# Order of the RMSNorm sums of squares: three sub-tiles interleaved, three PSUM banks open at once

## Chip, cores and metric

The kernel runs as one program on the 8 cores of one Trainium2 chip; each core works on its own slice of the frames and the cores exchange nothing. The metric is device time in microseconds (us) of the slowest core. TensorE is PE in the rows, VectorE DVE, ScalarE ACT, GpSimd POOL, SyncE SP.

## What is computed

The model is a two-layer trunk over frames of width 2048. Cut to what matters here:

```python
def rmsnorm(x, g):
    xf = x.astype(jnp.float32)
    r = lax.rsqrt(jnp.mean(xf * xf, axis=-1, keepdims=True) + EPS)
    return (xf * r).astype(x.dtype) * g

for i in range(2):                       # layer 0: gated conv, layer 1: causal pooling
    z = rmsnorm(x, mix_norm[i])
    y = conv_mixer(z) if i == 0 else pool_mixer(z)
    x = x + y
    z = rmsnorm(x, ffn_norm[i])
    x = x + (relu(z @ w1[i]) ** 2) @ w2[i]
return rmsnorm(x, final_norm)            # and the mixers' states
```

So there are five RMSNorms over all frames: before each mixer, before each MLP, and one at the end.

## The kernel before, in words

Each core has 2097 columns (frames with a halo, and sample frames), taken in two passes p = 0, 1 of T = 1049 columns (L590 to L601). Within a pass the activations x stay in SBUF in fp32, channels on the partitions: KC = 16 channel tiles m of 128, each with 1049 columns. The columns are cut into three sub-tiles s of 350, 350 and 349 columns, so that one matmul output fills part of one PSUM bank. X[m][s] is the tracked piece of x; Z[m][s] that of the bf16 input z of the matmuls.

Each pass calls load_pass (L320: DMA, PE transposes, copies by ACT and DVE in turn), norm(0), mixer_conv, norm(2), ffn(0), norm(1) in the mode "stats", mixer_pool, norm(3), ffn(1), norm(4) in the mode "final", store_pass (PE transposes, copies by ACT and DVE in turn, DMA). That is ten norms: six of mode "z", two "stats", two "final".

norm (L355) goes over the sub-tiles s. For each it takes one PSUM bank (next_bank, L256, hands out the 8 banks in turn). For m = 0 to 15 ACT squares x[m, s] into one of three buffers sq (NSQ = 3, L199) and PE multiplies that by a matrix of ones, which sums over the partitions and accumulates the 16 tiles in the bank (L361, L363). Then ACT takes the square root of the mean into rs (Sqrt, L365), DVE takes the reciprocal into rbuf (L367). In mode "z" DVE then makes the 16 tiles z = x * g * rbuf of this sub-tile (L373); in "final" it writes the same into x (L376); in "stats" nothing follows, and mixer_pool reads rbuf itself, for all columns of a channel tile at once (L472).

The order of the work is the order of the calls. Sched.op (L130) appends each instruction to the list of its engine; each engine runs its list strictly in that order (replay, L155), and waits come from who last wrote or read a buffer. So the list of PE holds all matmuls of one stage, then those of the norm behind it, then those of the next stage; ACT's and DVE's lists likewise.

The stages around a norm: mixer_conv ends with the output projection (L441), ffn with w2_group (L536). Both loop over m outside and s inside, and DVE adds each PSUM result to x[m, s] at once (tt, L451 and L548). The stage behind a norm begins with matmuls that each read all 16 Z[k][s] of one sub-tile (L410, L528): sub-tile 0, then 1, then 2, then the next output tile. Weights come in slabs by DMA into four buffers (load_slab, L299). ffn's first half also uses two buffers rt (rtb, L203) between ACT and DVE.

In the profile a line can be that of a helper: L277 is every ACT instruction, L294 every matmul, L289 every scalar_tensor_tensor (z among them), L285 every tensor_tensor, L297 every transpose, L367 the reciprocal.

Of the kernel before, what the change touches and what calls it, by code (L numbers as in the profile page):

```python
# [8 lines left out]
AF = mybir.ActivationFunctionType  # L9
# [5 lines left out]
EPS = 1e-6  # L15
# [150 lines left out]
def build_program(cfg):  # L166
    c = cfg
    D, DFF, KC, HC, HG, NG, PGC, T = c.D, c.DFF, c.KC, c.HC, c.HG, c.NG, c.PGC, c.T
    subs = c.subs
    NSUB = len(subs)  # L170
    nc = bass.Bass("TRN2", target_bir_lowering=False)

    def dram(name, shape, kind="ExternalInput"):
        return nc.dram_tensor(name, shape, F32, kind=kind).ap()
# [10 lines left out]
    out = dram("out", [c.NOUT, D], kind="ExternalOutput")  # L185

    with ExitStack() as es:
        def sb(name, shape, dt):
            return es.enter_context(nc.sbuf_tensor(name, shape, dt))

        x = sb("x", [128, KC, T], F32)
        z = sb("z", [128, KC, T], BF16)
# [5 lines left out]
        rbuf = sb("rbuf", [128, T], F32)  # L198
        NSQ = 3  # L199
        SUBW = max(n for _, n in subs)  # L200
        sq = [sb(f"sq{i}", [128, SUBW], BF16) for i in range(NSQ)]
        NRT = 2
        rtb = [sb(f"rt{i}", [128, SUBW], F32) for i in range(NRT)]  # L203
        rs = sb("rs", [128, SUBW], F32)
        cv_sb = sb("cv_sb", [128, NVEC * KC], F32)
        ident = sb("ident_sb", [128, 128], F32)
        ones = sb("ones", [128, 128], BF16)
# [8 lines left out]
        ps = es.enter_context(nc.psum_tensor("ps", [128, 8, 512], F32))  # L216

        S = Sched(nc, es)
# [4 lines left out]
        X = [[Res(f"x{m}_{s}") for s in range(NSUB)] for m in range(KC)]  # L223
# [14 lines left out]
        RB = [Res(f"rb{s}") for s in range(NSUB)]  # L238
        SQ = [Res(f"sq{i}") for i in range(NSQ)]
        RT = [Res(f"rt{i}") for i in range(NRT)]  # L240
        RS = Res("rs")
        BANK = [Res(f"bank{i}") for i in range(8)]
        CVEC = Res("cvec")
        IDENT = Res("ident")
        ONES = Res("ones")
# [8 lines left out]
        state = {"bank": 0, "slab": 0, "stage": 0, "sq": 0, "rt": 0, "alt": 0}  # L254

        def next_bank():  # L256
            b = state["bank"]
            state["bank"] = (b + 1) % 8
            return b
# [8 lines left out]
        def gv(i, m):  # L268
            return cv_sb[:, i * KC + m:i * KC + m + 1]

        def act_fn(out_, in_, func, scale=None, bias=None):
            kw = {}
            if scale is not None:
                kw["scale"] = scale
            if bias is not None:
                kw["bias"] = bias
            return lambda e: e.activation(out=out_, in_=in_, func=func, **kw)  # L277
# [10 lines left out]
        def stt(out_, in0, scalar, in1, op0, op1, reads, writes):  # L288
            return S.op("dve", lambda e: e.scalar_tensor_tensor(out=out_, in0=in0, scalar=scalar,  # L289
                                                               in1=in1, op0=op0, op1=op1),  # L290
                        reads, writes)

        def mm_fn(out_, lhsT, rhs, start, stop):
            return lambda e: e.matmul(out_, lhsT, rhs, start=start, stop=stop)  # L294
# [19 lines left out]
        for g, w in enumerate(WINDOWS):  # L314
            S.op("dve", (lambda g, w: lambda e: e.tensor_scalar(
                out=tab[:, g, :], in0=posv[:, :], scalar1=float(w), scalar2=None, op0=ALU.min))(g, w),
# [35 lines left out]
                    src_ = ps[:, bank, :].rearrange("p (q c) -> p q c", q=4)[:, :, :HALO]  # L352
                    copy_op(alt_eng(), hist[:, 4 * m4:4 * m4 + 4, :], src_, [BANK[bank]], [HIST])

        def norm(vec_idx, mode):  # L355
            for s, (c0, n) in enumerate(subs):
                bank = next_bank()
                for m in range(KC):
                    qi = state["sq"]
                    state["sq"] = (qi + 1) % NSQ  # L360
                    S.op("act", act_fn(sq[qi][:, :n], x[:, m, c0:c0 + n], AF.Square),  # L361
                         [X[m][s]], [SQ[qi]])
                    S.op("pe", mm_fn(ps[:, bank, :n], ones[:, :], sq[qi][:, :n], m == 0, m == KC - 1),  # L363
                         [SQ[qi], ONES], [BANK[bank]])
                S.op("act", act_fn(rs[:, :n], ps[:, bank, :n], AF.Sqrt, scale=1.0 / D, bias=EPS),  # L365
                     [BANK[bank]], [RS])
                S.op("dve", (lambda c0, n: lambda e: e.reciprocal(out=rbuf[:, c0:c0 + n], in_=rs[:, :n]))(c0, n),  # L367
                     [RS], [RB[s]])
                if mode == "stats":
                    continue  # L370
                for m in range(KC):
                    if mode == "z":
                        stt(z[:, m, c0:c0 + n], x[:, m, c0:c0 + n], gv(vec_idx, m), rbuf[:, c0:c0 + n],  # L373
                            ALU.mult, ALU.mult, [X[m][s], RB[s], CVEC], [Z[m][s]])
                    else:
                        stt(x[:, m, c0:c0 + n], x[:, m, c0:c0 + n], gv(vec_idx, m), rbuf[:, c0:c0 + n],  # L376
                            ALU.mult, ALU.mult, [X[m][s], RB[s], CVEC], [X[m][s]])
# [199 lines left out]
        def store_pass(p):  # L577
            if p == 0:
                segs = [(HALO, c.NA, 0)]
            else:  # L580
                segs = [(0, c.NBP, c.NA), (c.SAMP0, c.NS, c.NPC)]
            for (cs, cnt, r0) in segs:
                for o in range(0, cnt, 128):
                    n = min(128, cnt - o)
                    c0 = cs + o
                    ss = subs_overlapping(c0, n)
                    out_tile(lambda m, c0=c0, n=n: x[:, m, c0:c0 + n],
                             lambda m, ss=ss: [X[m][s] for s in ss], n, r0 + o)

        for p in range(2):  # L590
            load_pass(p)
            norm(0, "z")
            mixer_conv(p)
            norm(2, "z")
            ffn(0)
            norm(1, "stats")
            mixer_pool(p)
            norm(3, "z")
            ffn(1)
            norm(4, "final")  # L600
            store_pass(p)  # L601
# [60 lines left out]
def run(cfg, inputs):  # L662
    key = (cfg.D, cfg.DFF, cfg.NPC, cfg.NS, cfg.T, cfg.subs[0][1])
    if key not in _NC_CACHE:
        _NC_CACHE[key] = build_program(cfg)
    nc = _NC_CACHE[key]
    inputs = {k: np.ascontiguousarray(np.asarray(v, dtype=np.float32)) for k, v in inputs.items()}
    in_maps = [host_inputs(cfg, core, **inputs) for core in range(cfg.ncores)]
    res = run_bass_kernel_spmd(nc, in_maps, core_ids=list(range(cfg.ncores)))
    outs = [r["out"] for r in res.results]  # L670
    c = cfg
    n = c.ncores
    y_prompt = np.concatenate([o[0:c.NPC] for o in outs], axis=0)[None]
    y_sample = np.stack([o[c.NPC:c.NPC + c.NS] for o in outs], axis=0)
    b = c.NPC + c.NS
    conv_p = outs[n - 1][b:b + 2][None, None]
    conv_s = np.stack([o[b + 2:b + 4] for o in outs], axis=0)[None]
    pool_p = outs[n - 1][b + 4:b + 19][None, None]
    pool_s = np.stack([o[b + 19:b + 34] for o in outs], axis=0)[None]
    return (np.ascontiguousarray(y_prompt), np.ascontiguousarray(y_sample), np.ascontiguousarray(conv_p),  # L680
            np.ascontiguousarray(pool_p), np.ascontiguousarray(conv_s), np.ascontiguousarray(pool_s))
# [4 lines left out]
```

How the kernel before makes its waits and increments, by code:

```python
    def replay(self, eng, e):  # L155
        for waits, fns, key, inc in self.q[eng]:
            for k, v in waits:
                e.wait_ge(self.h[k], v)
            n = len(fns)
            for i, fn in enumerate(fns):
                inst = fn(e)
                if i == n - 1 and key is not None:
                    inst.then_inc(self.h[key], inc)
```

## Time and profile before

| what | value |
|---|---|
| time, median of 2 runs | 5305.22 us (5304.41 to 5306.03) |
| the profiled execution's own time | 5302.53 us |
| its span, slowest core | 5301.0 us (all cores: 5295.5 to 5301.0) |
| granted TensorE clock, mean of each core | 0.953 to 0.955 of full speed |
| PE busy / DVE busy / ACT busy | 4921.9 / 1980.2 / 703.6 us |

The span is the time from the first to the last instruction of one core in the profiled execution. The granted clock is a share of 2.4 GHz; 0.50 is the lower level, 1.2 GHz. Starts in the rows are us from the span's beginning. In a row of the timeline "x16" means 16 instructions merged into one row, and the bracket is the idle time of the engine before the row with who ended it.

### The profile page before, as it was taken

How to read it: one execution, taken by the hardware profiler on the slowest of the kernel's cores; microseconds unless marked ns; L12 is line 12 of the kernel's file. 1: busy time of each engine (PE TensorE's matmuls, PEld its weight loads, DVE VectorE, ACT ScalarE, POOL GpSimd, SP SyncE). 2: the span in 40 equal slices, each digit the busy share in tenths (PEclk: the TensorE clock that was granted, in tenths of full speed). 3: DMA queues.
4: the chain of work that ended last, by engine and by line, in shares of the span. 5: the costliest groups of instructions: out<-in, count | busy, mean ns of one | idle time of the engine just before them, and what ended most of it. 6: DMA issues, size and time to landing. Idle time of an engine off the chain costs nothing.

```text
span 5301.0 us, 84475 instructions; the slowest of 8 cores (5295.5 to 5301.0 us)
## 1 busy us (share of the span) xinstructions
PE 4921.9 (93%) x32192; PEld 3153.7 (59%) x32192; DVE 1980.2 (37%) x3514; ACT 703.6 (13%) x1579; POOL 337.4 (6%) x332
## 2 busy tenths in 40 slices
PE   6999899999957999999779998999999379999997
PEld 4666566666624666666446665666666146666664
DVE  4222333333366333333542323333333663333335
ACT  2110211000012111000221102100010121110002
POOL 0000000000000000000000000000000000000000
PEclk8999899999978999999889998999999689999998
DMA  5656455555515555555535654555554055555552
GB/s 112 74 72 75 55 78 74 72 74 77 74 16 54 75 72 76 76 72 72 112 90 74 78 73 56 72 72 76 76 72 71 10 56 74 78 73 72 75 78 76
DMA packets 539232, 379.96 MB, mean 72 GB/s; under 512 B 5972, under 2 KB 534612, under 8 KB 534612
## 3 DMA queue, kind: packets, MB, share of 16 engines
q0 software_dynamic: 533632, 339.76, 50.0%
q1 hardware_dynamic: 5209, 34.79, 1.9%
q8 instruction: 269, 4.41, 0.3%
q14 instruction: 122, 1.00, 0.1%
HBM read 696.95 MB, written 17.32 MB: 135 GB/s over the span
## 4 chain that ended last, share of the span: by engine, by line
PE 89%; DVE 8%; DMA 2%; issue 1%; ACT 0%; DVEq 0%; ACTq 0%; SPq 0%
PE ps L294 88%; DVE z L289 3%; DMA work<-xin 1%; DVE rbuf L367 1%; DVE work L492 1%; DVE work L289 1%; DVE x L289 1%; DMA out<-work 1%; PE ps L297 1%; DVE work L285 0%; ACT sq L277 0%; DVE work L392 0%; ACT rs L277 0%; DVE work L282 0%; DVEq L158 0%
## 5 line engine op out<-in xcount | busy, mean ns | idle before, releaser
L294 PE MATMUL ps<-z,slab 128*128 128x350 bf16 (+1 forms) x17280 | 2609.9, 314 | 236.0 <-DVE x L289 129.1
L294 PEld LDWEIGHTS ps<-z,slab 128*128 128x128 bf16 x17280 | 1685.4, 98 | 1155.5 <-issue 241.6
L294 PE MATMUL ps<-scr,slab 128*128 128x350 bf16 (+1 forms) x13824 | 2063.1, 311 | 0.0
L294 PEld LDWEIGHTS ps<-scr,slab 128*128 128x128 bf16 x13824 | 1340.8, 97 | 717.3
L285 DVE TENSOR_TENSOR x<-ps,x 128x350 f32<-128x350 f32 (+1 forms) x1632 | 852.9, 523 | 1188.0 <-PE ps L294 1186.5
L285 DVE TENSOR_TENSOR scr<-ps,rt 128x350 bf16<-128x350 f32 (+1 forms) x768 | 401.6, 523 | 1438.4 <-ACT rt L277 1438.4
L277 ACT ACTIVATE rt<-ps 128x350 f32<-128x350 f32 (+1 forms) x768 | 355.3, 463 | 2903.0 <-PE ps L294 2903.0
L304 POOL DMA_DIRECT2D slab<-w x256 | 258.0, 1008 | 3709.2 <-PE ps L294 3709.2
L277 ACT ACTIVATE sq<-x 128x350 bf16<-128x350 f32 (+1 forms) x480 | 195.4, 485 | 758.0 <-PE ps L294 430.2
L294 PE MATMUL ps<-sq,ones 128*128 128x350 bf16 (+1 forms) x480 | 176.2, 412 | 38.9 <-ACT sq L277 25.2
L285 DVE TENSOR_TENSOR work<-work,ps 128x350 f32<-128x350 f32 (+2 forms) x112 | 52.2, 466 | 334.4 <-PE ps L294 331.0
L294 PEld LDWEIGHTS ps<-sq,ones 128*128 128x128 bf16 x480 | 49.0, 102 | 164.1 <-issue 162.9
L289 DVE SCALAR_TENSOR_TENSOR z<-x,cv_sb,rbuf 128x350 bf16<-128x350 f32 (+1 forms) x288 | 143.7, 577 | 1.9 <-DVE rbuf L367 0.2
L277 ACT ACTIVATE work<-ps 128x350 f32<-128x350 f32 (+3 forms) x134 | 65.6, 500 | 440.9 <-PE ps L294 382.7
L304 POOL DMA_DIRECT2D slab<-w_in x48 | 54.9, 1145 | 809.3 <-PE ps L294 808.5
L289 DVE SCALAR_TENSOR_TENSOR work<-work,cv_sb 128x1049 f32<-128x1049 f32 (+1 forms) x64 | 84.0, 1313 | 47.6 <-ACT uhp L277 22.3
L367 DVE RECIPROCAL rbuf<-rs 128x350 f32<-128x350 f32 (+1 forms) x30 | 70.1, 2335 | 83.4 <-ACT rs L277 83.4
L297 PE MATMUL ps<-ident_sb,work 128*128 128x128 f32 (+2 forms) x304 | 46.3, 323 | 58.0 <-DMA work<-xin 58.0
L285 DVE TENSOR_TENSOR scr<-ps,work 128x350 bf16<-128x350 f32 (+2 forms) x112 | 51.2, 469 | 104.0 <-PE ps L294 102.4
L297 PEld LDWEIGHTS ps<-ident_sb,work 128*128 128x128 f32 (+2 forms) x304 | 43.2, 179 | 61.2 <-issue 61.2
L297 PE MATMUL ps<-ident_sb,x 128*128 128x128 f32 (+3 forms) x288 | 36.2, 288 | 33.3 <-DVE work L282 26.9
L277 ACT ACTIVATE work<-work,cv_sb 128x1049 f32<-128x1049 f32 (+1 forms) x32 | 37.5, 1171 | 219.0 <-DVE work L392 113.3
(35 smaller groups left out, 449.9 us busy)
## 6 DMA issues: line engine op xcount, KB each, us to landing
slab<-w POOLq DMA_DIRECT2D x256, 1024.0 KB, 10.4
slab<-w_in POOLq DMA_DIRECT2D x48, 1024.0 KB, 11.4
work<-xin SPq DMA_DIRECT2D x16, 1024.0 KB
slab<-w_out POOLq DMA_DIRECT2D x16, 1024.0 KB, 10.3
out<-work SPq DMA_DIRECT2D x15, 1024.0 KB
slab<-pool_w POOLq DMA_DIRECT2D x8, 512.0 KB, 5.5
out<-work SPq DMA_DIRECT2D x1, 960.0 KB
work<-xin SPq DMA_DIRECT2D x2, 200.0 KB
```

Source lines behind the costliest of these rows:

```text
L277: return lambda e: e.activation(out=out_, in_=in_, func=func, **kw)
L285: return S.op("dve", lambda e: e.tensor_tensor(out=out_, in0=in0, in1=in1, op=op), reads, writes)
L289: return S.op("dve", lambda e: e.scalar_tensor_tensor(out=out_, in0=in0, scalar=scalar, in1=in1, op0=op0, op1=op1), reads, writes)
L294: return lambda e: e.matmul(out_, lhsT, rhs, start=start, stop=stop)
L297: return lambda e: e.transpose(out_, in_, idn)
L304: S.dma("pool", lambda e: e.dma_start(out=view, in_=src_ap), slab_sem[i], reads=(), writes=[SLABR[i]])
L367: S.op("dve", (lambda c0, n: lambda e: e.reciprocal(out=rbuf[:, c0:c0 + n], in_=rs[:, :n]))(c0, n), [RS], [RB[s]])
L492: S.op("dve", (lambda i, zb, b0, ln, w: lambda e: e.tensor_tensor_scan(out=pa[i][:, b0:b0 + ln], data0=zb[:, b0:b0 + ln], data1=zb[:, b0 - ...
```

## The change

norm takes the three banks first, then issues all 48 pairs of Square and ones-matmul, with m outside and s inside (order "m", the default), or with s outside (order "s", used for the norm behind load_pass). The three Sqrts and reciprocals follow, each sub-tile with a buffer of its own (the two rt buffers and rs), and after them the z tiles (or x tiles) of all three sub-tiles. The number of instructions of each kind stays.

```diff
-        def norm(vec_idx, mode):
+        def norm(vec_idx, mode, order="m"):
+            banks = [next_bank() for _ in subs]
+            rsb = [(rtb[0], RT[0]), (rtb[1], RT[1]), (rs, RS)]
+            assert NSUB <= 3
+            pairs = ([(m, s) for m in range(KC) for s in range(NSUB)] if order == "m"
+                     else [(m, s) for s in range(NSUB) for m in range(KC)])
+            for (m, s) in pairs:
+                c0, n = subs[s]
+                qi = state["sq"]
+                state["sq"] = (qi + 1) % NSQ
+                S.op("act", act_fn(sq[qi][:, :n], x[:, m, c0:c0 + n], AF.Square), [X[m][s]], [SQ[qi]])
+                S.op("pe", mm_fn(ps[:, banks[s], :n], ones[:, :], sq[qi][:, :n], m == 0, m == KC - 1),
+                     [SQ[qi], ONES], [BANK[banks[s]]])
             for s, (c0, n) in enumerate(subs):
-                bank = next_bank()
-                for m in range(KC):
-                    qi = state["sq"]
-                    state["sq"] = (qi + 1) % NSQ
-                    S.op("act", act_fn(sq[qi][:, :n], x[:, m, c0:c0 + n], AF.Square),
-                         [X[m][s]], [SQ[qi]])
-                    S.op("pe", mm_fn(ps[:, bank, :n], ones[:, :], sq[qi][:, :n], m == 0, m == KC - 1),
-                         [SQ[qi], ONES], [BANK[bank]])
-                S.op("act", act_fn(rs[:, :n], ps[:, bank, :n], AF.Sqrt, scale=1.0 / D, bias=EPS),
-                     [BANK[bank]], [RS])
-                S.op("dve", (lambda c0, n: lambda e: e.reciprocal(out=rbuf[:, c0:c0 + n], in_=rs[:, :n]))(c0, n),
-                     [RS], [RB[s]])
-                if mode == "stats":
-                    continue
+                bank = banks[s]
+                rsx, RSX = rsb[s]
+                S.op("act", act_fn(rsx[:, :n], ps[:, bank, :n], AF.Sqrt, scale=1.0 / D, bias=EPS),
+                     [BANK[bank]], [RSX])
+                S.op("dve", (lambda c0, n, rsx: lambda e: e.reciprocal(out=rbuf[:, c0:c0 + n], in_=rsx[:, :n]))(c0, n, rsx),
+                     [RSX], [RB[s]])
+            if mode == "stats":
+                return
+            for s, (c0, n) in enumerate(subs):
                 for m in range(KC):
                     if mode == "z":
                         stt(z[:, m, c0:c0 + n], x[:, m, c0:c0 + n], gv(vec_idx, m), rbuf[:, c0:c0 + n],
...
-            norm(0, "z")
+            norm(0, "z", order="s")
```

## Rows read from the trace of the kernel before

**Rows 1.** The page: busy time by engine, and the chain's shares by engine

```profile
PE 4921.9 (93%) x32192; PEld 3153.7 (59%) x32192; DVE 1980.2 (37%) x3514; ACT 703.6 (13%) x1579; POOL 337.4 (6%) x332
...
PE 89%; DVE 8%; DMA 2%; issue 1%; ACT 0%; DVEq 0%; ACTq 0%; SPq 0%
```

**Rows 2.** Chain of waits around norm(2) of pass 0: start us, us, what

```profile
558.45 2.35 DVE rbuf L367
560.90 5.14 DVE z L289 x11
...
589.69 2.49 PE ps L294 x8
```

**Rows 3.** Timeline of DVE, the same norm: start us, us, what

```profile
551.64 0.52 DVE L285 TENSOR_TENSOR x<-ps,x 128x349 f32<-128x349 f32 x1 [1.86 <-PE ps L294]
558.45 2.34 DVE L367 RECIPROCAL rbuf<-rs 128x350 f32<-128x350 f32 x1 [6.30 <-ACT rs L277]
560.90 7.99 DVE L289 SCALAR_TENSOR_TENSOR z<-x,cv_sb,rbuf 128x350 bf16<-128x350 f32 x16
568.81 2.33 DVE L367 RECIPROCAL rbuf<-rs 128x350 f32<-128x350 f32 x1
...
581.58 7.97 DVE L289 SCALAR_TENSOR_TENSOR z<-x,cv_sb,rbuf 128x349 bf16<-128x349 f32 x16
```

**Rows 4.** Timeline of PE, the same norm

```profile
551.37 0.61 PE L294 MATMUL ps<-sq,ones 128*128 128x350 bf16 x3
552.41 5.10 PE L294 MATMUL ps<-sq,ones 128*128 128x350 bf16 x13 [0.44 <-ACT sq L277]
...
579.38 3.97 PE L294 MATMUL ps<-z,slab 128*128 128x350 bf16 x16 [2.79 <-DVE z L289]
589.69 2.79 PE L294 MATMUL ps<-z,slab 128*128 128x349 bf16 x9 [6.35 <-DVE z L289]
```

**Rows 5.** Timeline of ACT, the same norm

```profile
551.77 5.14 ACT L277 ACTIVATE sq<-x 128x350 bf16<-128x350 f32 x13 [96.70 <-PE ps L294]
557.89 0.46 ACT L277 ACTIVATE rs<-ps 128x350 f32<-128x350 f32 x1 [0.97 <-PE ps L294]
558.25 6.52 ACT L277 ACTIVATE sq<-x 128x350 bf16<-128x350 f32 x16
565.52 0.46 ACT L277 ACTIVATE rs<-ps 128x350 f32<-128x350 f32 x1 [0.75 <-DVE z L289]
```

**Rows 6.** Timeline of ACT, an early square before the "stats" norm of pass 0

```profile
1446.04 0.49 ACT L277 ACTIVATE sq<-x 128x350 bf16<-128x350 f32 x1 [58.48 <-DVE x L285]
```

**Rows 7.** Timeline of ACT, norm(3) of pass 0

```profile
1635.38 5.11 ACT L277 ACTIVATE sq<-x 128x350 bf16<-128x350 f32 x13 [22.67 <-PE ps L294]
1641.04 0.46 ACT L277 ACTIVATE rs<-ps 128x350 f32<-128x350 f32 x1 [0.55 <-PE ps L294]
```

**Rows 8.** Timeline of ACT, norm(0) of pass 0, behind load_pass

```profile
57.68 6.35 ACT L277 ACTIVATE sq<-x 128x350 bf16<-128x350 f32 x16
64.72 0.46 ACT L277 ACTIVATE rs<-ps 128x350 f32<-128x350 f32 x1 [0.69 <-PE ps L294]
```

**Rows 9.** Stretches: us, busy of PE, PEld, DVE, ACT, POOL, granted clock, DMA share, GB/s

```profile
551.77:558.45 6.68, 4.77 (x15) 1.29 (x13) 0.39 (x1) 5.70 (x15) 1.14 (x1) 0.74 0.50 50
1635.38:1641.61 6.23, 4.21 (x15) 1.24 (x13) 0.45 (x2) 5.68 (x15) 1.14 (x1) 1.00 1.15 124
589.69:593.00 3.31, 3.31 (x13) 1.76 (x14) 0.72 (x2) 0.00 (x0) 0.00 (x0) 0.57 0.02 5
593.00:600.00 7.00, 7.00 (x49) 4.56 (x47) 1.57 (x3) 1.39 (x3) 0.00 (x0) 1.00 0.00 0
```

**Rows 10.** Timeline of ACT, the "stats" norm of pass 0

```profile
1501.47 5.11 ACT L277 ACTIVATE sq<-x 128x350 bf16<-128x350 f32 x13 [47.79 <-PE ps L294]
```

**Rows 11.** Timeline of DVE, the end of that norm and the start of mixer_pool

```profile
1522.95 2.34 DVE L367 RECIPROCAL rbuf<-rs 128x349 f32<-128x349 f32 x1 [5.29 <-ACT rs L277]
1525.25 0.12 DVE L464 MEMSET work<- 128x32 f32 x2
```

## Prediction

> **What bounds the kernel now.** I read the page first, then the chain of waits, then the timelines of DVE, ACT and PE around single norms, last the clock by stretches. The page shows PE busy for 93% of the span and carrying 89% of the chain, so the matmul stages are PE's, and DVE holds 8% [rows 1]. The chain of waits shows where DVE's share lies: in each norm the chain leaves PE, runs through reciprocal, z tiles, reciprocal, z tiles, and comes back to PE with the matmuls on sub-tile 2 [rows 2].
>
> The timeline of DVE shows norm(2) of pass 0 in full. The last update of x ends at 551.64 + 0.52 = 552.16. Then DVE has nothing to do for 6.30 us until the first Sqrt is there; from 558.45 to 581.58 + 7.97 = 589.55 it works without a hole, 31.1 us for three reciprocals and 48 z tiles [rows 3]. PE gets its first 16 matmuls per sub-tile in between and waits for each sub-tile's z; the real start is at 589.69, when the last sub-tile is there [rows 4]. So the time of a norm is two pieces in a row: from the last x to the first Sqrt (ACT squares, PE sums), then DVE's chain. The squares of sub-tiles 1 and 2 are in neither piece: ACT does them from 558.25 on, in 6.52 us each, beneath DVE's work on the sub-tile before [rows 5].
>
> A second thing to see: ACT does not run ahead of PE. It can square only three tiles early, because there are three sq buffers and PE takes the sums only behind all matmuls of the stage before. One early square is at 1446 [rows 6]; ACT then idles (96.70 us before norm(2)) until PE's first sums, x3 at 551.37, free the buffers [rows 4, 5]. So 13 of sub-tile 0's 16 squares lie behind the last matmul.
>
> **The change part by part.** It adds no instruction and removes none; it moves the first Sqrt behind all 48 squares, and the z tiles behind all three reciprocals.
>
> *Squares.* PE's list still has all sums behind the stage's matmuls, and there are still three sq buffers. So interleaving over m starts nothing earlier: three squares are early, as now, and 45 lie behind the last matmul where 13 lay before the first Sqrt. The spacing of squares: one takes 0.49 us [rows 6], 13 take 5.11, so (5.11 - 0.49)/12 = 0.385 us from start to start [rows 7]; 16 take 6.35 behind the load, 0.391 [rows 8], and 6.52 beneath DVE, 0.402, with the hitch of a fresh start [rows 5]. I take 0.392: 45 x 0.392 = 17.64 us. Ends: 0.385 gives 17.33, 0.402 gives 18.09.
>
> Whether it is ACT, PE or the ring of three that sets 0.385 no row tells. The Trainium skill (ScalarE: Activation LUTs, What ACT_TABLE_LOAD costs) gives an ACTIVATE without pointer operands 186 ns and 0.833 ns per element, with 93 ns of overlap between neighbours; as an estimate from that page 350 columns would come every 385 ns. By that rule ACT itself is the limit, other banks cannot shorten it, and the cost of the change would lie at the low end, 89 us; the trace agrees with 0.385 where the clock was 1.00 [rows 7, 9].
>
> *The wait ahead of Sqrt.* Now ACT waits for the last sum: 0.97, 0.75, 0.55 us [rows 5, 7]. In the new order sub-tile 0's last square is followed by two other squares (order "m") or 32 (order "s"), so its sum is done when Sqrt's turn comes: I take no wait; at worst the 0.97 stays. From the start of the 13 squares to Sqrt it is 6.12 us now in norm(2) and 5.66 in norm(3), mean 5.89 [rows 5, 7]. The first Sqrt therefore comes 17.64 - 5.89 = 11.75 us later. Behind the load no square is early: 48 x 0.392 = 18.82 against 64.72 - 57.68 = 7.04 [rows 8], 11.78 us later.
>
> *DVE's chain.* Same instructions. Now reciprocal to first z is 2.45 us, 16 z tiles 568.81 - 560.90 = 7.91 [rows 3]. Three reciprocals in a row start 2.33 - 0.08 = 2.25 apart, if they overlap as a reciprocal does with the z tile ahead of it (560.90 + 7.99 = 568.89 against 568.81): 3 x 2.25 + 2 x 7.91 + 7.97 = 30.5, with one wait for a result 30.7. I take 30.6, 0.5 less than 31.1; at worst nothing is saved. The Sqrts of sub-tiles 1 and 2 take 0.46 us each beneath the first reciprocal.
>
> *PE's restart.* Its matmuls on sub-tiles 0 and 1 (3.97 us at the low clock [rows 4]) still fit beneath the next 7.9 us of z tiles, and the start on sub-tile 2 follows the last z. That start is at a granted clock of 0.57 over 3.31 us and 1.00 afterwards already now [rows 9], though PE did sums and two groups of matmuls shortly before. The new hole between sums and sub-tile 0 is 3 x 2.25 + 7.9 = 14.7 us; I cost it at nothing, since the two groups that come behind it are the same. At worst another 3.3 us run at half speed, 1.65 us per norm. It can give nothing back while the restart is cold; were it warm, 1.4 us per norm.
>
> *Sum.* The eight norms with z or x tiles: 11.75 - 0.5 = 11.25 us each, 90. The "stats" norms have no z tiles, and now each reciprocal lies beneath the squares of the next sub-tile. From first square to last reciprocal's end: now 1522.95 + 2.34 - 1501.47 = 23.82 [rows 10, 11]; then 17.64, 0.56 from Sqrt to reciprocal [rows 3, 5], 2 x 2.25 + 2.34 = 6.84, together 25.04. The two holes that vanish in the squares are paid back by two reciprocals: 1.2 us longer, twice 2.4. What follows in mixer_pool is DVE's own work and moves as a whole; the store behind norm(4) waits for DVE's last x tiles and moves too. Sum 90 + 2.4 = 92 us on the profiled execution's 5302.5, 5395; the median shown is 2.7 us above that execution, so 5397 us.
>
> The ends: 0.385 throughout, 8 x 10.94 + 2 x 0.9 = 89, 5394. With 0.402, the 0.97 kept and nothing saved on DVE, 8 x (18.09 + 0.97 - 5.89) = 105 and 2 x (18.09 + 0.97 + 0.56 + 7.1 - 23.82) = 6, 111 us, 5416.
>
> **Rivals.** *One: the interleaved squares hide beneath the matmuls of the stage before.* For it: ACT idles there (96.70 us), and x becomes final m by m. Then only the last three squares would follow the last matmul: 3 x 0.392, 0.97 for the sum, 0.56 to the reciprocal, so 554.5 in place of 558.45. Six norms gain 4.0 + 0.5 = 4.5 us, 27; the two behind the load cannot and lose 11.3 each, 23; the two "stats" norms end at 1501.47 + 1.18 + 0.97 + 0.56 + 6.84 = 1511.0 in place of 1525.3, 29 gained. That is 33 us less, 5272: not slower. It decides if PE takes sums between the stage's matmuls; against it stand PE's list and the three buffers.
>
> *Two: sums into one bank are what spaces the squares, and three banks close them up.* Then PE's own pace at the low clock, 3.97 / 16 = 0.25 us per matmul [rows 4], would set theirs: 45 x 0.25 = 11.25; 8 x (11.25 - 5.89 - 0.5) = 39, "stats" 2 x (11.25 + 0.56 + 6.84 - 23.82) = -10; 29 us, 5334. Against it: the first three sums follow each other far closer than 0.385 in one and the same bank, all three within 0.61 us [rows 4].
>
> *Three: the new order pays every wait again.* The three buffers are given back by sums at the low clock (0.74 over the first squares [rows 9]), 0.402 holds for all 45, Sqrt still waits and DVE saves nothing: 5416; with a longer cold restart 13 us more. It decides from 13 us per norm on. For it: the clock falls while PE does only sums; against it: 13 squares in a stretch at 0.74 also took only 5.14 us [rows 5, 9].
>
> **How the numbers follow.** The forecast, 5397 us, gets 0.83; rival one 0.03, two 0.04, three 0.10. The range 5383 to 5420 goes from the low end with a warm restart (5394 less 8 x 1.4) to a little above rival three's 5416; it leaves out one and two, most of a longer cold restart, and what I have not thought of. Two per cent, about what a measurement of this kernel can tell from no change, are 106 us: 5411. The forecast is 1.7% above before, slower but within that bound, as are rivals one and two; only rival three lies above. Faster by over 2%: 0.01, kept for what no case names; within: 0.89; slower: 0.10.
>
> **What would show it.** In the changed profile of norm(2), right if: about 45 squares in one row of some 17.6 us, then three Sqrts in a row; DVE idle for about 18 us ahead of three reciprocals in a row (now 6.30), then 48 z tiles in 23.8 us; PE idle for about 15 us between sums and sub-tile 0. Wrong if squares lie among the matmuls of the stage before (one), if they are spaced well below 0.38 us (two), or if Sqrt waits or the matmuls behind the last z stay at the low clock for much longer than 3.3 us (three).

## The result: 1.7% slower, and the profile after

The changed kernel takes 5395.85 us (median of all 11 runs; 5394.8 over the six that the ratio uses); the ratio to the kernel before is 1.0169, 95% interval 1.0155 to 1.0183, or 90 us on 5304.75. The forecast was 5397. In some executions the cores of one die run at a lower granted clock and take longer, whatever the kernel; the ratios leave these out, where every execution of a run had such a die its number below is the span of the other die, and the cores shown ran at the usual clock. The profiled execution took 5395.44 us, span 5393.9.

The page of the changed kernel, busy time by engine and the chain's shares by engine:

```profile
PE 4938.5 (92%) x32192; PEld 3163.8 (59%) x32192; DVE 1975.7 (37%) x3514; ACT 699.5 (13%) x1579; POOL 337.4 (6%) x332
...
PE 89%; DVE 7%; DMA 2%; issue 2%; ACT 1%; DVEq 0%; ACTq 0%; SPq 0%
```

The counts are those of before [rows 1] on every engine; DVE and ACT are even busy a little less. Nothing was added to the work. What grew is mostly time in which PE is idle: the span less PE's busy time was 5301.0 - 4921.9 = 379 us and is 5393.9 - 4938.5 = 455; PE's busy time grew by 17 us for the same matmuls, at a granted clock of 0.947 to 0.951 in place of 0.953 to 0.955.

The timeline of ACT in norm(2) of pass 0, changed kernel (start us, us, what):

```profile
564.19 17.79 ACT L277 ACTIVATE sq<-x 128x350 bf16<-128x350 f32 x45 [106.22 <-PE ps L294]
581.89 0.78 ACT L277 ACTIVATE rt<-ps 128x350 f32<-128x350 f32 x2
582.57 0.45 ACT L277 ACTIVATE rs<-ps 128x349 f32<-128x349 f32 x1
```

45 squares stand in one row behind the last matmul, where 13 stood ahead of the first Sqrt [rows 5]. ACT had been idle for 106 us: no square more than the three early ones was done beneath the stage before. The Sqrts (now into rt, rt and rs) follow with no wait. From the first late square to the first Sqrt it is 581.89 - 564.19 = 17.70 us, where it was 6.12.

The timeline of DVE there:

```profile
564.05 0.52 DVE L285 TENSOR_TENSOR x<-ps,x 128x349 f32<-128x349 f32 x1 [1.86 <-PE ps L294]
582.43 4.54 DVE L373 RECIPROCAL rbuf<-rt 128x350 f32<-128x350 f32 x2 [17.86 <-ACT rt L277]
586.88 2.28 DVE L373 RECIPROCAL rbuf<-rs 128x349 f32<-128x349 f32 x1
589.08 23.66 DVE L289 SCALAR_TENSOR_TENSOR z<-x,cv_sb,rbuf 128x350 bf16<-128x350 f32 x48
```

DVE idles 17.86 us, not 6.30 [rows 3], and then does three reciprocals and 48 z tiles in 589.08 + 23.66 - 582.43 = 30.3 us, not 31.1. From the first late square to the last z tile: 48.55 us, where it was 589.55 - 551.77 = 37.78.

The timeline of PE there:

```profile
564.83 17.61 PE L294 MATMUL ps<-sq,ones 128*128 128x350 bf16 x45 [0.44 <-ACT sq L277]
597.11 4.82 PE L294 MATMUL ps<-z,slab 128*128 128x350 bf16 x16 [14.67 <-DVE z L289]
605.01 4.21 PE L294 MATMUL ps<-z,slab 128*128 128x350 bf16 x16 [3.08 <-DVE z L289]
612.89 2.49 PE L294 MATMUL ps<-z,slab 128*128 128x349 bf16 x8 [3.66 <-DVE z L289]
```

PE idles 14.67 us between the sums and sub-tile 0; its two groups of 16 still fit beneath the z tiles, and the real start waits for the last of them, as before [rows 4].

Stretches of the same norm (us, busy of PE, PEld, DVE, ACT, POOL, granted clock, DMA share, GB/s):

```profile
564.20:567.00 2.80, 1.98 (x8) 0.57 (x6) 0.37 (x1) 2.80 (x8) 1.14 (x1) 1.00 0.00 0
...
570.00:573.00 3.00, 3.00 (x9) 0.75 (x8) 0.00 (x0) 3.00 (x9) 0.00 (x0) 0.50 1.17 128
...
579.00:581.90 2.90, 2.32 (x8) 0.76 (x8) 0.00 (x0) 2.90 (x9) 0.00 (x0) 1.00 0.00 0
...
612.89:616.20 3.31, 3.31 (x14) 1.75 (x15) 0.71 (x2) 0.00 (x0) 0.00 (x0) 0.57 0.02 5
616.20:620.00 3.80, 3.80 (x28) 2.51 (x26) 0.57 (x2) 0.93 (x2) 0.00 (x0) 1.00 0.00 0
```

Beneath the sums the clock falls to the 1.2 GHz level and comes back; the restart on sub-tile 2 has 0.57 over 3.31 us, exactly what it had before [rows 9]. The longer hole cost nothing on the path.

In the "stats" norm of pass 0 the changed kernel's timeline of ACT and chain of waits show:

```profile
1526.61 17.76 ACT L277 ACTIVATE sq<-x 128x350 bf16<-128x350 f32 x45 [52.56 <-PE ps L294]
```

```profile
1547.08 4.48 DVE rbuf L373 x2
1551.71 1.32 DVE work L289
```

From the first late square to the last reciprocal's end it is 1547.08 + 4.48 - 1526.61 = 24.95 us; it was 23.82 [rows 10, 11].

Norm by norm, from the first late square to the last result on DVE: behind the load 50.1 us against 38.8, norm(2) 48.6 against 37.8, norm(3) 48.5 against 37.3, "stats" 25.0 against 23.8. Over both passes the eight norms with z or x tiles are 10.7 to 11.3 us longer. Eight times 11 and twice 1.1 are 90 us: the whole difference.

### The profile page after: what moved, and what is told of

The parts are those of the page before. It is cut to its first block, busy times and chain, and to the rows that moved or that the text cites. A ratio compares the mean times of both kernels' runs of the same rounds, so it can differ in the third digit from the quotient of the medians.

```text
span 5393.9 us, 84807 instructions; the slowest of 8 cores (5383.3 to 5393.9 us)
## 1 busy us (share of the span) xinstructions
PE 4938.5 (92%) x32192; PEld 3163.8 (59%) x32192; DVE 1975.7 (37%) x3514; ACT 699.5 (13%) x1579; POOL 337.4 (6%) x332
## 4 chain that ended last, share of the span: by engine, by line
PE 89%; DVE 7%; DMA 2%; issue 2%; ACT 1%; DVEq 0%; ACTq 0%; SPq 0%
PE ps L294 88%; DVE z L289 3%; DMA work<-xin 1%; DVE work L499 1%; DVE work L289 1%; DVE x L289 1%; PE ps L297 1%; DMA out<-work 1%; DVE rbuf L373 1%; ACT sq L277 0%; DVE work L285 0%; ACT rt L277 0%; DVE work L399 0%; ACT rs L277 0%; DVE work L282 0%
## 5 line engine op out<-in xcount | busy, mean ns | idle before, releaser
L373 DVE RECIPROCAL rbuf<-rt 128x350 f32<-128x350 f32 x20 | 45.4, 2312 | 179.9 <-ACT rt L277 179.9
L297 PEld LDWEIGHTS ps<-ident_sb,x 128*128 128x128 f32 (+3 forms) x288 | 41.9, 170 | 54.5 <-issue 54.0
```

The source lines that it names most:

```text
L297: return lambda e: e.transpose(out_, in_, idn)
L373: S.op("dve", (lambda c0, n, rsx: lambda e: e.reciprocal(out=rbuf[:, c0:c0 + n], in_=rsx[:, :n]))(c0, n, rsx), [RSX], [RB[s]])
```

## The experiments

My theory: a norm lasts from the last x to the first z tile's Sqrt and then DVE's chain; the change puts 45 late squares ahead of that Sqrt where there were 13, and the interleaving cannot start squares earlier because three sq buffers and PE's list forbid it. Rivals: the interleaving itself (sums to three open banks in turn) costs; or the new buffers; or the place of the Sqrt alone, not of the z tiles.

**Order "s" everywhere.** One default changed against the changed kernel:

```diff
-        def norm(vec_idx, mode, order="m"):
+        def norm(vec_idx, mode, order="s"):
```

> The changed kernel with order "s" in all ten norms: each bank gets its 16 sums in a row, only the place of the Sqrts and of the z tiles behind all 48 squares stays. My theory (the first Sqrt comes behind 45 late squares in ACT's list, where it came behind 13): as the changed kernel, 5395 within 4 us, the squares still about 0.39 us apart. Rival (the interleaving over m, with sums going to three open banks in turn, is what costs): 5305 to 5350.

Measured 5400.7, beside 5305.7 for the kernel before on the same chip, one run each. The timeline of ACT in norm(2), on core 4, and a stretch of the same norm:

```profile
563.45 18.09 ACT L277 ACTIVATE sq<-x 128x350 bf16<-128x350 f32 x45 [96.70 <-PE ps L294]
581.45 0.80 ACT L277 ACTIVATE rt<-ps 128x350 f32<-128x350 f32 x2
```

```profile
579.00:581.50 2.50, 2.50 (x7) 0.62 (x6) 0.00 (x0) 2.50 (x8) 0.00 (x0) 0.50 0.00 0
```

The same 45 squares with 16 sums per bank in a row cost nearly the same. So interleaving, and open banks, are not what costs; the order of the squares hardly matters at all as long as all 48 stand ahead of the Sqrts. It came out a little above my 5395 within 4: the squares take 18.09 us here, not 17.79. The granted clock was 0.50 to 0.51 here from 567 to the last squares, where the changed kernel's was back at 1.00 from 579; what the lower level costs with three buffers is worked out at the runs with six and two. Why the clock stayed low was not settled.

**Sqrt and reciprocal early, z tiles late.** The squares loop over s outside, Sqrt and reciprocal of a sub-tile stand right behind its squares; the z tiles stay behind all three:

```diff
-            for (m, s) in pairs:
...
             for s, (c0, n) in enumerate(subs):
+                for m in range(KC):
+                    qi = state["sq"]
+                    state["sq"] = (qi + 1) % NSQ
+                    S.op("act", act_fn(sq[qi][:, :n], x[:, m, c0:c0 + n], AF.Square), [X[m][s]], [SQ[qi]])
+                    S.op("pe", mm_fn(ps[:, banks[s], :n], ones[:, :], sq[qi][:, :n], m == 0, m == KC - 1),
+                         [SQ[qi], ONES], [BANK[banks[s]]])
                 bank = banks[s]
```

> Order "s", Sqrt and reciprocal of a sub-tile right behind its own 16 squares as before the change; the z tiles of all three sub-tiles still behind the third reciprocal. My theory (the z tiles of sub-tile 0 must not wait for the squares of sub-tiles 1 and 2): nearly nothing comes back. From the first late square: two periods of 7.63 us and 5.89 us to the third Sqrt, 0.56, one reciprocal 2.33, 48 z tiles 23.66, together 47.8 us against 48.55 now, times eight, and about 1 us less in each stats norm: 5387. Rival (only the place of the Sqrt among ACT's squares matters, DVE's list does not): 5305 to 5310. Rival (interleaving): 5305.

Measured 5384.1 and 5384.4. The timeline of DVE in norm(2), core 0:

```profile
567.21 2.34 DVE L372 RECIPROCAL rbuf<-rt 128x350 f32<-128x350 f32 x1 [6.29 <-ACT rt L277]
574.78 2.34 DVE L372 RECIPROCAL rbuf<-rt 128x350 f32<-128x350 f32 x1 [5.23 <-ACT rt L277]
582.37 2.34 DVE L372 RECIPROCAL rbuf<-rs 128x349 f32<-128x349 f32 x1 [5.24 <-ACT rs L277]
584.62 23.66 DVE L289 SCALAR_TENSOR_TENSOR z<-x,cv_sb,rbuf 128x350 bf16<-128x350 f32 x48
```

The first reciprocal is back at 6.29 us of idle time, as before the change, and it helps next to nothing: DVE idles ahead of the second and third as well, since the z tiles that filled those holes stand behind them in its list. An early Sqrt is worth only what DVE's list lets follow it.

**Z tiles back behind their own reciprocal.** The run before, plus:

```diff
-            if mode == "stats":
-                return
-            for s, (c0, n) in enumerate(subs):
+                if mode == "stats":
+                    continue
                 for m in range(KC):
```

> As the run before it, but with the z tiles of a sub-tile right behind its reciprocal; of the change only the three banks taken up front and a buffer of its own for each Sqrt are left. My theory: back to the kernel before, 5305 within 4 us. Rival (buffers or banks of the change cost something by themselves): between 5310 and 5395.

Measured 5305.7 to 5307.4 beside 5305.7: all of it is back. Banks taken up front and a buffer for each Sqrt cost and bring nothing above 2 us.

**48 square buffers in the new order.** The z tiles are dead while a norm sums (behind the pool mixer only once its last matmuls have read them); squares go there:

```diff
-                qi = state["sq"]
-                state["sq"] = (qi + 1) % NSQ
-                S.op("act", act_fn(sq[qi][:, :n], x[:, m, c0:c0 + n], AF.Square), [X[m][s]], [SQ[qi]])
-                S.op("pe", mm_fn(ps[:, banks[s], :n], ones[:, :], sq[qi][:, :n], m == 0, m == KC - 1),
-                     [SQ[qi], ONES], [BANK[banks[s]]])
+                S.op("act", act_fn(z[:, m, c0:c0 + n], x[:, m, c0:c0 + n], AF.Square), [X[m][s]], [Z[m][s]])
+                S.op("pe", mm_fn(ps[:, banks[s], :n], ones[:, :], z[:, m, c0:c0 + n], m == 0, m == KC - 1),
+                     [Z[m][s], ONES], [BANK[banks[s]]])
```

> The changed kernel, order "m" and all, but the squares are written into the z tiles themselves, which nobody needs at that time, so there are 48 buffers in place of three. My theory (three buffers are why interleaving starts nothing early): ACT squares beneath the stage before, all but the last three; 48 sums in 7.2 us follow the last matmul, the first reciprocal starts about 7.5 us behind the last x update and the norm ends 0.3 us earlier than before the change; stats norms end 10 us earlier; the two behind the load keep their 11 us. Sum near zero against before: 5305, range 5295 to 5320. Rival (ACT cannot get to the squares, because x is not final or ACT's list holds them up): 5380 to 5395.

Measured 5306.5 to 5312.9 us (spans of the four cores of one die; cores of the kernel before on that chip: 5293 to 5307). Timelines of ACT, then PE, norm(2), on core 7:

```profile
559.89 0.50 ACT L277 ACTIVATE z<-x 128x350 bf16<-128x350 f32 x1 [1.89 <-DVE x L285]
562.27 0.49 ACT L277 ACTIVATE z<-x 128x349 bf16<-128x349 f32 x1 [1.88 <-DVE x L285]
568.59 0.82 ACT L277 ACTIVATE rt<-ps 128x350 f32<-128x350 f32 x2 [5.82 <-PE ps L294]
```

```profile
561.39 7.40 PE L294 MATMUL ps<-z,ones 128*128 128x350 bf16 x48
```

Now the squares come one by one, 1.89 us of idle time apart, each behind its DVE update of x: beneath the output projection, as the interleaved order allows. Only one is left behind the last matmul, and 48 sums pass in 7.40 us. This is what the order was able to do, and what three buffers kept from it. It makes good the loss and gains nothing on the kernel before: all 48 sums stand ahead of the first Sqrt, which comes 568.59 - 561.39 = 7.2 us behind the first of them, where it was 557.89 - 551.37 = 6.5 before the change [rows 4, 5].

**Six buffers, two buffers.** Only `NSQ = 3` changed, to 6 and to 2.

> The changed kernel with six sq buffers in place of three. My theory (each buffer more is one square more beneath the stage before, 0.393 us off the path, in the eight norms that have matmuls ahead of them; spacing unchanged): 3 x 0.393 x 8 = 9.4 us less, 5385. Rival (the number of buffers sets the spacing of the squares): clearly under 5380.

> The changed kernel with two sq buffers. If the loop square, sum, buffer free again (about 1.0 to 1.2 us by the rows: square at 551.77, its sum over at 552.72 and later at the low clock) just fits three buffers, two of them space the squares 0.5 to 0.6 us apart: 46 to 48 squares in each of ten norms cost 0.11 to 0.21 us more each, 50 to 100 us, 5445 to 5495. If ACT alone sets the spacing with room to spare: 5398 to 5400, one square more behind the matmuls.

Six: 5379.7 us (median of five, each the slowest core of one die; 5302.2, taken the same way, for the kernel before beside it), 77.5 above before, so some 12 below the changed kernel, not 9.4. The rival, that the number of buffers sets the spacing, is thus right in small part. Two: 5482.7, ratio 1.0337 (1.0313 to 1.0362). Timeline of ACT in norm(2), six buffers, core 2, then two buffers:

```profile
561.83 16.25 ACT L277 ACTIVATE sq<-x 128x350 bf16<-128x350 f32 x42 [99.08 <-PE ps L294]
577.98 0.78 ACT L277 ACTIVATE rt<-ps 128x350 f32<-128x350 f32 x2
```

```profile
574.23 0.88 ACT L277 ACTIVATE sq<-x 128x349 bf16<-128x349 f32 x2 [0.16 <-PE ps L294]
575.28 0.88 ACT L277 ACTIVATE sq<-x 128x350 bf16<-128x350 f32 x2 [0.17 <-PE ps L294]
...
581.08 0.88 ACT L277 ACTIVATE sq<-x 128x349 bf16<-128x349 f32 x2 [0.30 <-PE ps L294]
582.27 0.88 ACT L277 ACTIVATE sq<-x 128x350 bf16<-128x350 f32 x2 [0.31 <-PE ps L294]
```

With two buffers ACT waits for PE behind each pair: one turn of the ring is 575.28 - 574.23 = 1.05 us at first and 582.27 - 581.08 = 1.19 us later on. The stretches of that norm give the clock:

```profile
574.00:576.00 2.00, 1.14 (x5) 0.38 (x4) 0.00 (x0) 1.67 (x5) 0.00 (x0) 1.00 0.96 73
...
578.00:582.00 4.00, 2.79 (x7) 0.73 (x7) 0.00 (x0) 3.05 (x8) 0.00 (x0) 0.50 1.06 98
```

A turn is 1.05 us at 2.4 GHz and 1.19 at 1.2 GHz. Three buffers on that turn would give, as an estimate, 0.35 and 0.397 us per square; ACT's own pace, seen with six buffers, is (16.25 - 0.49)/41 = 0.384, though the granted clock was 0.61 there from 568 to 571. So three buffers keep up at the high clock and are just short at the low one. That fits the (17.79 - 0.49)/44 = 0.393 of the changed kernel, whose clock was low for part of the row, the (18.09 - 0.49)/44 = 0.400 of order "s", and the 3 us or so that six buffers gained beyond the three squares.

**A version that beats both.** Squares go into the z tiles, m by m, beneath the stage before; the sums run sub-tile by sub-tile, each with its Sqrt, reciprocal and z tiles right behind. Behind the load everything goes sub-tile by sub-tile. Against the changed kernel, in part:

```diff
-            for (m, s) in pairs:
+            def square(m, s):
                 c0, n = subs[s]
...
+                S.op("act", act_fn(z[:, m, c0:c0 + n], x[:, m, c0:c0 + n], AF.Square), [X[m][s]], [Z[m][s]])
+            if order == "m":
+                for (m, s) in pairs:
+                    square(m, s)
             for s, (c0, n) in enumerate(subs):
+                for m in range(KC):
+                    if order == "s":
+                        square(m, s)
+                    S.op("pe", mm_fn(ps[:, banks[s], :n], ones[:, :], z[:, m, c0:c0 + n], m == 0, m == KC - 1),
+                         [Z[m][s], ONES], [BANK[banks[s]]])
...
-            if mode == "stats":
-                return
-            for s, (c0, n) in enumerate(subs):
+                if mode == "stats":
+                    continue
```

> Squares into the z tiles as in the run with 48 buffers, m by m beneath the stage before; but the sums run sub-tile by sub-tile and Sqrt, reciprocal and z tiles of a sub-tile come right behind its own sums; behind the load everything goes sub-tile by sub-tile as before the change. My theory (a norm lasts from the last x until the first Sqrt, then DVE's 31 us): the first reciprocal comes 2.4 us of sums and 0.6 us behind the last matmul, 4 us earlier than before the change in six norms, 24 us; the two stats norms end 14 us earlier, 28 us; nothing behind the load: 5253, faster than both kernels by about 1%. Rival (the early squares or the sums at full clock disturb the stage before): 5290 or more.

Measured 5262.6 and 5263.1; ratio to before 0.992 (0.9896 to 0.9944). Timelines of PE, then DVE, norm(2), and of both in the "stats" norm of pass 0:

```profile
549.86 7.31 PE L294 MATMUL ps<-z,ones 128*128 128x350 bf16 x48
```

```profile
553.07 2.34 DVE L377 RECIPROCAL rbuf<-rt 128x350 f32<-128x350 f32 x1 [2.41 <-ACT rt L277]
```

```profile
1497.35 7.31 PE L294 MATMUL ps<-z,ones 128*128 128x350 bf16 x48
```

```profile
1505.32 2.34 DVE L377 RECIPROCAL rbuf<-rs 128x349 f32<-128x349 f32 x1
```

The first reciprocal comes 553.07 - 549.86 = 3.2 us behind the first sum, where it was 558.45 - 551.37 = 7.1 [rows 3, 4]; DVE idles 2.41 us, not 6.30. The "stats" norm of pass 0 ends 1505.32 + 2.34 - 1497.35 = 10.3 us behind its first sum, where it was 24.2. Both are about as expected. The gain is 42 us, not 52. On the core shown the miss lies around norm(3), behind the pool mixer; its timeline of ACT, then the mixer's last matmuls on PE in this run and in the kernel before:

```profile
1620.46 5.14 ACT L277 ACTIVATE z<-x 128x350 bf16<-128x350 f32 x12 [3.13 <-PE ps L294]
1625.51 0.43 ACT L277 ACTIVATE rt<-ps 128x350 f32<-128x350 f32 x1
```

```profile
1592.72 28.83 PE L294 MATMUL ps<-z,slab 128*128 128x349 bf16 x160 [60.51 <-DVE x L289]
```

```profile
1609.29 25.85 PE L294 MATMUL ps<-z,slab 128*128 128x349 bf16 x160 [58.59 <-DVE x L289]
```

There the z tiles are not dead: the mixer's matmuls read them group by group, so the last 12 squares wait for the last group and Sqrt waits behind them. The mixer's 160 matmuls themselves took 3 us longer, at a granted clock of 0.85 from 1612 to 1621.39, where the kernel before had 1.00 from 1625 to 1634.97. From the last reciprocal of the "stats" norm to the first of norm(3) it is 120.7 us, where it was 118.7 and 4 less were expected; with pass 1 (134.0, it was 132.3) that is 12 us, nearly the whole miss on this core. Core 4 shows the same; on core 0 the two stretches are 0.6 and 1.2 us shorter than before, and the clock was 1.00. So the stage before is disturbed, as the rival had it, at this one norm and on some cores; whether the early squares are what lowers the clock was not tried.

**The first norm inside the load.** The run before, with a sub-tile's norm issued as soon as the load has its columns (in part; norm gets an argument `only` for it):

```diff
+                for s, (s0, sn) in enumerate(subs):
+                    if c0 < s0 + sn <= c0 + n:
+                        norm(0, "z", order="s", only=s)
             if p == 1:
...
-            norm(0, "z", order="s")
```

> The run before, and the first norm of each pass done inside the load: a sub-tile's squares, sums, Sqrt, reciprocal and z tiles come as soon as its columns are there. The load waits for its transfers, with DVE and ACT mostly idle. Now 96.4 us from the start to the last z tile; with some 18 us of ACT and DVE work per sub-tile behind each third of the load, three times 22 us behind the first 17 us, 83 us: 13 us less in each pass, 26 in all: 5227. If the later tiles' copies, queued behind the z tiles, hold up the transfers: no gain, 5253. If they hide altogether: 42 less, 5211.

Measured 5247.9 to 5249.8; ratio to before 0.9893 (0.9874 to 0.9913). The timeline of DVE, the z tiles of norm(0), pass 0 and then pass 1:

```profile
37.10 7.99 DVE L289 SCALAR_TENSOR_TENSOR z<-x,cv_sb,rbuf 128x350 bf16<-128x350 f32 x16 [0.24 <-DVE rbuf L382]
...
77.63 7.96 DVE L289 SCALAR_TENSOR_TENSOR z<-x,cv_sb,rbuf 128x349 bf16<-128x349 f32 x16 [0.17 <-DVE rbuf L382]
```

```profile
2643.72 7.99 DVE L289 SCALAR_TENSOR_TENSOR z<-x,cv_sb,rbuf 128x350 bf16<-128x350 f32 x16 [0.17 <-DVE rbuf L382]
...
2684.98 7.97 DVE L289 SCALAR_TENSOR_TENSOR z<-x,cv_sb,rbuf 128x349 bf16<-128x349 f32 x16 [0.17 <-DVE rbuf L382]
```

Pass 0 ends its first norm at 85.6 us, against 96.4 before the change and 83 expected. Pass 1, from its first store (2594.97) to the last z tile, takes 98.0 us, where the run before took 101.3: only 3 us gained. In pass 1 the chain of waits from 2631.3 to the last z tile holds no transfer: the sums, transposes, z tiles and copies of the thirds take turns in it, so the norm's work replaces the waiting for transfers more than it hides beneath it. That is 15 us of the 26 hoped for.

## Why the prediction was right or wrong, point by point

**The time and the mechanism held.** 5397 was forecast, 5395.85 measured. The first Sqrt was to come 17.64 - 5.89 = 11.75 us later; in norm(2) it came 17.70 - 6.12 = 11.58 later. Sqrt was to wait for nothing: it waits for nothing. DVE's chain was to shrink from 31.1 to 30.6: it shrank to 30.3, the three reciprocals starting 2.23 us apart. The longer hole on PE was costed at nothing: the restart is the same row at 0.57. The "stats" norms were to lose 1.2 us and lost 1.1. The other eight were to lose 11.25 each and lost 10.7 to 11.3; that the total came within 2 us is in part luck: with order "s", where the clock stayed low, the same 45 squares of norm(2) take 0.3 us more.

**The step that failed is the one on what can be told from no change.** I wrote that two per cent are about what a measurement of this kernel can tell, and put 0.89 on a result within that bound and 0.10 on slower. The interval of the ratio is 1.0155 to 1.0183, 0.14% to each side: a loss of 1.7% stands twelve such half-widths clear of nothing. The times before said so already: 5304.41 and 5306.03 lie 0.03% apart. The sum itself, 92 us with ends of 89 and 111, excluded no change altogether, and the chances should have said slower. What failed is thus the scatter set against the sum, not a term of the sum.

**Rival one** fell, by its own point of decision: the squares stayed behind PE's list and the three buffers. The run with 48 buffers shows that the buffers alone kept the squares from lying beneath the stage before. It does not show rival one's 5272: there all 48 sums still followed the last matmul, where that rival left three, and the time only came back to about the kernel before. Sums among the stage's own matmuls were not tried.

**Rival two** fell: the spacing was 0.393 with three open banks and 0.400 with one bank at a time, far from 0.25, and the floor seen with six buffers is ACT's 0.384. That floor is what the Trainium skill's figures (ScalarE: Activation LUTs, What ACT_TABLE_LOAD costs) give as an estimate, 385 ns. The rival's 0.25 was also a misreading: the 16 matmuls of 3.97 us [rows 4] were not at the low clock, the granted clock there, from 579.38 to 583.35, was 0.63. At 1.00, 48 sums in a row take 7.31 us in the version that beats both, 0.152 each; at half that clock it would be 0.30, as an estimate.

**Rival three** was right that at the low clock the sums give the three buffers back late. But it put 0.402 on all 45 squares, 0.97 us on the wait ahead of Sqrt and no saving on DVE, 1.9 us per norm above the forecast. Measured were 0.393, no wait and 0.8 us saved, and the restart of PE was no longer than before.

## What to carry to other kernels

Grouping like work (all squares, all Sqrts, all z tiles) across sub-tiles breaks a pipeline if the last engine in the chain sets the time: here DVE needs 31 us per norm, and its start moved from behind 13 squares to behind 45. An interleaved order starts work earlier only if the producer has buffers to run ahead and the consumer's list has its part at that point; look for both before counting the gain. And an estimate should be held against the scatter of the runs shown, not against a round bound.

## What the runs showed of the hardware that was not expected

The pace of a ring of small buffers between ACT and PE depends on PE's granted clock: one turn (square, sum, buffer free) is 1.05 us at 2.4 GHz and 1.19 us at 1.2 GHz with two buffers. As an estimate from that, 0.35 and 0.397 us per square against ACT's 0.384, three buffers suffice at one level and fall just short at the other. PE's clock fell beneath sums that came every 0.39 us (0.50 from 570 to 573) and came back beneath the same sums (1.00 from 579 to 581.9), while with order "s" it stayed at 0.50 to the end of them (579 to 581.5); what made that difference was not tried.
